# Splitting a weight tile on GpSimd in two instructions instead of eight

## The chip, the cores and the metric

The kernel runs on one core of one Trainium2 chip. The metric is the device time of one execution in microseconds; for the kernel before it is the median of three runs. The engines are named as in the profile: PE is TensorE (PEld its weight loads), DVE is VectorE, ACT is ScalarE, POOL is GpSimd, SP is SyncE, which here only issues transfers. A name with a q (DVEq) is the engine's sequencer: a drain or a wait.

## The reference, cut to what matters

Two transformer-like blocks are applied in turn to 512 tokens of width 1024, in float32:

```python
def first_block(x, mem, ...):
    h = rms_norm(x, pre_norm_g)
    a_u, a_v, sq, sk, sv, mq, z = split(h @ w_in)
    y_a = chunked_spatial_gating(gelu(a_u), gelu(a_v), ...)   # normalizes v over groups of 128
    y_b = sliding_window_attention(sq, sk, sv, sinks, rel_bias)
    mk, mv = split(rms_norm(mem, mem_norm_g) @ w_mem_kv)
    y_c = memory_cross_attention(mq, mk, mv)
    y = concatenate([y_a, y_b, y_c]) * silu(z)
    return x + rms_norm(y @ w_out, post_norm_g)

def second_block(x, ...):
    h = rmsnorm(x, attn_norm)
    q, k, v, iq, ik, iw, z, xbc, dt_raw, gate_a, gate_b = split(h @ w_in)
    q, k = rope(rmsnorm(q)), rope(rmsnorm(k))
    y_attn = dsa_attention(q, k, v, iq, ik, iw)       # keys chosen by an index score, top 128
    xs, bs, cs = split(silu(causal_depthwise_conv(xbc, conv_w, conv_b)))   # 4 taps
    y_ssd = gated_group_rmsnorm(ssd_chunked(xs, dt, A, bs, cs) + d_skip * xs, z)
    merged = sigmoid(gate_a) * (y_attn @ w_attn_branch) + sigmoid(gate_b) * (y_ssd @ w_ssd_branch)
    x = x + merged @ w_out
    return x + hier_moe(rmsnorm(x, ffn_norm), ...)    # 32 experts, two for each token
```

## The kernel before, in words

Every dense product up to the experts is done in three passes, so that it keeps float32 precision: both factors are split into a high part of TensorE's reduced float32 format (`F32R`) and a low part that holds the rest, and TensorE adds high times high, low times high and high times low (`matmul3`, lines 134 to 136). The high and low parts of the activations (`hi`, `lo`) come from ScalarE and VectorE. Those of the weights (`w_hi`, `w_lo`) come from GpSimd.

The weights pass in 76 tiles. A tile is half of the contraction (512 of 1024 rows) by up to 512 columns: 128 partitions by 4 chunks by 512 columns. SyncE loads it into one of two buffers of `stage`; GpSimd splits it into the buffer of the same number of `w_hi` and `w_lo`; TensorE multiplies with it, 48 matmuls for most tiles. GpSimd waits for the load and for TensorE's use of the tile two before (`w_used`); TensorE waits for `w_split`; SyncE loads the tile after next when `w_split` says that `stage` is free. So GpSimd is at most one tile ahead of the one that TensorE works on. Most tiles are 512 columns wide, ten are 256 (one projection of the first block, four of the state-space part) and two are 104.

A split (`split`, line 478) multiplies each of the four chunks by 1.0 into the reduced format (line 482), drains, and subtracts the result from the original (line 485). These eight instructions are all that GpSimd does before the experts; from the routing on it issues gathers and scatters and splits nothing.

The order of work on each engine is written out by hand, one program an engine. Beside the splits run, on VectorE: the normalizations and row scalings (lines 1334, 1498 to 1501), the normalization of v (1395 to 1411), both softmaxes (1457 to 1466, 1612 to 1615), the search for the top 128 keys (1570 to 1589), the normalization and rope of the queries (1536, 1538, 1354 to 1361), the convolution (`convolve`: four scalings, line 1671, and twelve taps, line 1675, for each of six pieces), and the masks of the state-space part (1709 to 1732). PSUM is handed between TensorE and its two readers in turns (`Turns`); `turn_rows` (line 614) and `turn_back` (line 822) are transposes of VectorE's and ScalarE's results on TensorE.

Of the kernel before, what the change touches and what calls it, by code (L numbers as in the profile page):

```python
# [7 lines left out]
F32 = mybir.dt.float32  # L8
F32R = mybir.dt.float32r
ALU = mybir.AluOpType  # L10
# [3 lines left out]
P = 128  # L14
# [4 lines left out]
HALF = KC // 2  # L19
# [67 lines left out]
def pair_of(step):  # L87

    return PAIRS + step // 3 if step % 3 == 2 else 2 * (step // 3) + step % 3
# [49 lines left out]
def program(nc, d, out):  # L139
# [11 lines left out]
    with ExitStack() as ctx:  # L151
        def sb(name, shape, dt=F32):
            return ctx.enter_context(nc.sbuf_tensor(name, shape, dt))

        def sem(name):
            return ctx.enter_context(nc.semaphore(name))
# [5 lines left out]
        unit = sb("unit", [P, 1])  # L162
# [24 lines left out]
        def at(name, kib, shape, dt=F32):  # L187
            size = int(np.prod(shape[1:])) * 4
            assert kib * 1024 + size <= ARENA * 1024, name
            return nc.alloc_sbuf_tensor_at(name, shape, dt, offset=base + int(kib * 1024))  # L190
# [4 lines left out]
        stage = at("stage", 150, [P, 2, HALF, 512])  # L195
        w_hi, w_lo = at("w_hi", 166, [P, 2, HALF, 512], F32R), at("w_lo", 182, [P, 2, HALF, 512], F32R)
# [82 lines left out]
        w_split = sem("w_split")  # L279
# [197 lines left out]
        @block.gpsimd  # L477
        def _(pool):
            def split(b, n):

                for k in range(HALF):
                    nc.gpsimd.tensor_tensor(w_hi[:, b, k, 0:n], stage[:, b, k, 0:n], unit[:].broadcast_to([P, n]), ALU.mult)  # L482
                pool.drain()  # L483
                for k in range(HALF):
                    last = nc.gpsimd.tensor_tensor(w_lo[:, b, k, 0:n], stage[:, b, k, 0:n], w_hi[:, b, k, 0:n].bitcast(F32), ALU.subtract)  # L485
                last.then_inc(w_split, 1)

            def split_job(i, n=512):
                for b in range(2):
                    pool.wait_ge(w_in_sem[b], 32 * i + 32)  # L490
                    pool.wait_ge(w_used, 2 * i + (b - 1))
                    split(b, n)

            nc.gpsimd.memset(unit[:], 1.0)
            pool.drain()
            for b in range(2):
                pool.wait_ge(w_in_sem[b], 32)
                split(b, 512)
            with pool.Fori(1, JOB_MQ) as i:
                split_job(i)  # L500
            split_job(JOB_MQ, 256)
            with pool.Fori(JOB_MQ + 1, JOB_SMALL) as i:
                split_job(i)
            split_job(JOB_SMALL, SMALL)
            with pool.Fori(JOB_SMALL + 1, JOB_Z) as i:
                split_job(i)
            with pool.Fori(JOB_Z, JOB_Z + 4) as i:
                split_job(i, 256)
            with pool.Fori(JOB_Z + 4, JOBS) as i:
                split_job(i)  # L510

            pool.wait_ge(tile_rows, TT + 1)
            for b in (0, 1):
                nc.gpsimd.memset(xg[b][:], 0.0)

            def gather(s):
                q = pair_of(s)
                nc.gpsimd.indirect_dma_start(xg[s % 3][:], None, rows_dram, bass.IndirectOffsetOnAxis(ap=row_u[:, q:q + 1], axis=0),
                                             bounds_check=S - 1, oob_is_err=False).then_inc(xg_in[s % 3], 16)

            def overflow(o):
                for h in range(2):
                    where = bass.IndirectOffsetOnAxis(ap=over_u[:, 2 * o + h:2 * o + h + 1], axis=0)
                    for c, w in ((0, e_gate), (1, e_up)):
                        nc.gpsimd.indirect_dma_start(w_gu[4 + h][:, c].rearrange("p k n -> p (k n)"), None,
                                                     w.rearrange("e (p k) n -> (e p) (k n)", p=P), where,
                                                     bounds_check=N_EXP * P - 1, oob_is_err=False).then_inc(gu_in[4 + h], 16)
                    nc.gpsimd.indirect_dma_start(w_dn[4 + h][:].rearrange("p f n -> p (f n)"), None,
                                                 e_down.rearrange("e (p f) n -> (e p) (f n)", p=P), where,
                                                 bounds_check=N_EXP * P - 1, oob_is_err=False).then_inc(dn_in[4 + h], 16)  # L530

            def scatter(s):
                q = pair_of(s)
                pool.wait_ge(y_ready, s + 1)
                nc.gpsimd.indirect_dma_start(y_dram, bass.IndirectOffsetOnAxis(ap=out_u[:, q:q + 1], axis=0), yg[s % 3][:], None,  # L535
                                             bounds_check=2 * S - 1, oob_is_err=False).then_inc(y_out[s % 3], 16)

            pool.wait_ge(rows_saved, 16)
            pool.wait_ge(table_ready, 1)
            nc.gpsimd.memset(xg[2][:], 0.0)  # L540
            pool.drain()
            for s in range(3):
                gather(s)
            overflow(0)
            for s in range(STEPS):
                if s + 3 < STEPS:
                    pool.wait_ge(turned, s + 1)
                    gather(s + 3)
                if s > 0:
                    if s % 3 == 0:  # L550
                        pool.wait_ge(gu_done, s)
                        pool.wait_ge(dn_done, s)
                        overflow(s // 3)
                    scatter(s - 1)
            scatter(STEPS - 1)
# [1406 lines left out]
```

## Time and profile before

| | us |
|---|---|
| median of 3 runs | 1612.78 (1605.93 to 1613.36) |
| the profiled execution | 1613.36 |
| its span, first to last instruction | 1611.5 |
| TensorE busy | 1401.6 |
| GpSimd busy | 820.7 |
| VectorE busy | 629.2 |
| multiplications of the split (line 482), 304 | 325.2 |
| subtractions of the split (line 485), 304 | 396.9 |
| idle time of GpSimd before line 482, until TensorE | 472.8 |

The profile is of one execution. Busy time of TensorE is modelled, so that 87% does not mean that it runs at its peak. A timeline row gives the start, the length of a run of equal instructions and their count, and in brackets how long the engine had been idle before and what ended that. An instruction's length holds any time in which it stood at its engine without getting on. The granted clock (PEclk) is TensorE's, as a share of full speed.

### The profile page before, as it was taken

The page shows a single profiled execution, that of the slowest core. Times are in us where ns is not written, and L with a number is a line of the kernel's source. Part 1 is how long each engine was busy: PE and PEld are TensorE (multiplying, and loading weights), DVE is VectorE, ACT ScalarE, POOL GpSimd, SP SyncE. Part 2 cuts the span into 40 slices and gives each one's busy share as a digit, 9 for nine tenths or more (in the row PEclk, how much of TensorE's full clock was granted, in tenths as well). Part 3 has the DMA queues.
Part 4 walks back from the last instruction along what each step waited for, and adds up shares of the span by engine and source line. Part 5 has one row for each costly group of instructions (what it writes and reads, how often), then busy time and mean ns, then how long its engine had stood idle before and what let it go on. Part 6 is the DMA issues. An engine that isn't in the chain of part 4 may idle for free.

```text
span 1611.5 us, 18194 instructions
## 1 busy us (share of the span) xinstructions
PE 1401.6 (87%) x7092; PEld 1033.3 (64%) x7092; DVE 629.2 (39%) x937; ACT 375.4 (23%) x724; POOL 820.7 (51%) x712
## 2 busy tenths in 40 slices
PE   5898889589967799898999999989898499999993
PEld 4777777477746578687787888877776333333331
DVE  3131252424878155227656456553321411111112
ACT  3211143311122345101122544241103011111110
POOL 7678704546638500288867433787692122233320
PEclk9899989799978999899999999999998599999997
DMA  5523200132112200024121212352246069999964
GB/s 186 133 66 105 78 27 27 37 119 90 58 47 105 79 1 1 20 85 149 61 83 60 80 40 66 132 221 81 76 165 279 13 266 377 376 372 375 368 238 172
DMA packets 84947, 214.18 MB, mean 133 GB/s; under 512 B 23476, under 2 KB 32388, under 8 KB 71556
## 3 DMA queue, kind: packets, MB, share of 16 engines
q1 hardware_dynamic: 61932, 198.18, 33.2%
q0 software_dynamic: 13824, 8.44, 1.8%
q10 hardware_dynamic: 9112, 6.46, 1.4%
q8 instruction: 56, 0.92, 0.2%
q14 instruction: 23, 0.19, 0.0%
HBM read 254.95 MB, written 25.17 MB: 174 GB/s over the span
## 4 chain that ended last, share of the span: by engine, by line
PE 39%; issue 12%; PEld 11%; DVE 11%; POOL 9%; DVEq 5%; ACT 4%; DMA 3%; POOLq 2%; PEldq 2%; ACTq 1%; SPq 0%
PE ps L935 9%; PE ps L134 5%; POOL w_lo L485 5%; PE ps L947 5%; PE ps L135 5%; PE ps L136 5%; PEld ps L134 4%; PEld ps L135 4%; PEld ps L136 4%; POOL w_hi L482 4%; PE ps L802 2%; PE ps L709 2%; POOLq L483 2%; DVE top L1581 2%; DVEq L1584 2%
## 5 line engine op out<-in xcount | busy, mean ns | idle before, releaser
L482 POOL TENSOR_TENSOR w_hi<-stage,unit 128x512 fp32r<-128x512 f32 (+2 forms) x304 | 325.2, 1100 | 483.8 <-PE ps L136 472.8
L485 POOL TENSOR_TENSOR w_lo<-stage,w_hi 128x512 fp32r<-128x512 f32 (+2 forms) x304 | 396.9, 1336 | 10.8
L134 PE MATMUL ps<-hi,w_hi 128*128 128x512 f32 (+1 forms) x600 | 239.5, 399 | 25.6 <-POOL w_lo L485 10.3
L136 PE MATMUL ps<-lo,w_hi 128*128 128x512 f32 (+1 forms) x600 | 236.9, 395 | 0.0
L135 PE MATMUL ps<-hi,w_lo 128*128 128x512 f32 (+1 forms) x600 | 236.6, 394 | 0.0
L134 PE MATMUL ps<-w_hi,hi 128*128 128x512 f32 (+3 forms) x560 | 200.1, 357 | 15.4 <-POOL w_lo L485 9.3
L135 PE MATMUL ps<-w_hi,lo 128*128 128x512 f32 (+3 forms) x560 | 198.1, 354 | 0.0
L136 PE MATMUL ps<-w_lo,hi 128*128 128x512 f32 (+3 forms) x560 | 197.8, 353 | 0.0
L935 PE MATMUL ps<-w_gu,xT 128*64 128x512 f32 x768 | 173.0, 603 | 4.5 <-DMA w_gu<-w_up,over_u 3.1
L134 PEld LDWEIGHTS ps<-hi,w_hi 128*128 128x128 f32 x600 | 116.3, 194 | 55.6 <-issue 14.4
L136 PEld LDWEIGHTS ps<-lo,w_hi 128*128 128x128 f32 x600 | 116.0, 193 | 24.0
L135 PEld LDWEIGHTS ps<-hi,w_lo 128*128 128x128 f32 x600 | 116.4, 194 | 23.1
L134 PEld LDWEIGHTS ps<-w_hi,hi 128*128 128x128 f32 x560 | 107.8, 193 | 34.6 <-issue 13.5
L1927 DVE TENSOR_TENSOR xT<-ps,ffn_kp 128x1024 f32<-128x1024 f32 x24 | 29.4, 1225 | 252.5 <-PE ps L927 252.5
L935 PEld LDWEIGHTS ps<-w_gu,xT 128*64 128x64 f32 x768 | 55.4, 138 | 104.4 <-issue 100.2
L135 PEld LDWEIGHTS ps<-w_hi,lo 128*128 128x128 f32 x560 | 107.8, 193 | 14.3 <-issue 0.2
L136 PEld LDWEIGHTS ps<-w_lo,hi 128*128 128x128 f32 x560 | 107.7, 192 | 14.5
L947 PE MATMUL ps<-w_dn,actT 128*64 128x512 f32 x384 | 87.6, 598 | 1.0 <-ACT actT L1320 1.0
L535 POOL DMA_INDIRECT y_scratch<-yg,out_u x24 | 24.2, 1007 | 124.5 <-ACT yg L1310 122.3
L995 ACT ACTIVATE pr<-pr,sm 128x256 f32<-128x256 f32 (+3 forms) x80 | 42.7, 534 | 62.6 <-DVE sm L1615 51.0
L947 PEld LDWEIGHTS ps<-w_dn,actT 128*64 128x64 f32 x384 | 25.5, 136 | 45.5 <-issue 41.7
L1675 DVE SCALAR_TENSOR_TENSOR xsT<-cpad,cols,xsT 128x512 f32<-128x512 f32 x48 | 52.6, 1155 | 0.9
(405 smaller groups left out, 1803.0 us busy)
## 6 DMA issues: line engine op xcount, KB each, us to landing
stage<-w_in SPq DMA_DIRECT2D x84, 512.0 KB, 4.5
w_gu<-w_gate SPq DMA_DIRECT2D x32, 1024.0 KB, 12.2
w_gu<-w_up SPq DMA_DIRECT2D x32, 1024.0 KB, 14.5
w_dn<-w_down SPq DMA_DIRECT2D x32, 1024.0 KB, 10.4
stage<-w_out SPq DMA_DIRECT2D x16, 512.0 KB, 4.5
stage<-w_ssd_branch SPq DMA_DIRECT2D x16, 512.0 KB, 4.4
stage<-w_in SPq DMA_DIRECT2D x20, 256.0 KB, 3.0
stage<-w_attn_branch SPq DMA_DIRECT2D x8, 512.0 KB, 4.2
```

The source lines that it names most:

```text
L134: pe.matmul(out, x[0], w[0], start=first, stop=False)
L135: pe.matmul(out, x[1], w[0], start=False, stop=False)
L136: return pe.matmul(out, x[0], w[1], start=False, stop=last)
L482: nc.gpsimd.tensor_tensor(w_hi[:, b, k, 0:n], stage[:, b, k, 0:n], unit[:].broadcast_to([P, n]), ALU.mult)
L483: pool.drain()
L485: last = nc.gpsimd.tensor_tensor(w_lo[:, b, k, 0:n], stage[:, b, k, 0:n], w_hi[:, b, k, 0:n].bitcast(F32), ALU.subtract)
L709: last = pe.matmul(p_v[:, HD * h:HD * (h + 1)], pT(b)[:, h, P * kb:P * (kb + 1)], values(b, h, kb), start=(kb == 0), stop=(kb == nkb(b) - 1))
L802: last = pe.matmul(s[:, i, 0:P * (n + 1)].rearrange("p (t k) -> p t k", k=P), qT2[:, 4 * (g // 2) + i, P * n:P * (n + 1)], kT2[g % 2][g // ...
L935: last = pe.matmul(p_gu[h], xT[:, k, h], w_gu[b][:, :, k, :], start=(k == 0), stop=(k == KC - 1))
L947: last = pe.matmul(p_dn[h, c, :], actT[:, f, h], w_dn[b][:, f, 512 * c:512 * (c + 1)], start=(f == 0), stop=(f == 1))
L995: last = A.activation(dst[:, h, 0:width], src[:, h, 0:width], ACT.Exp, bias=sm[:, 2, k, h:h + 1], accum_out=sm[:, 1, k, h:h + 1])
L1675: V.scalar_tensor_tensor(dst[:, c, :], cpad[:, c, k:k + S], tap(k, c), dst[:, c, :], ALU.mult, ALU.add)
```

## The change

The four multiplications over one chunk each become one over all four chunks, and the four subtractions likewise. The drain between them and the semaphore at the end stay. The factor 1.0 is read through a view that repeats it over chunks and columns.

```diff
             def split(b, n):
 
-                for k in range(HALF):
-                    nc.gpsimd.tensor_tensor(w_hi[:, b, k, 0:n], stage[:, b, k, 0:n], unit[:].broadcast_to([P, n]), ALU.mult)
+                hi_, lo_, whole = w_hi[:, b, :, 0:n], w_lo[:, b, :, 0:n], stage[:, b, :, 0:n]
+                nc.gpsimd.tensor_tensor(hi_, whole, unit[:].unsqueeze(1).broadcast_to([P, HALF, n]), ALU.mult)
                 pool.drain()
-                for k in range(HALF):
-                    last = nc.gpsimd.tensor_tensor(w_lo[:, b, k, 0:n], stage[:, b, k, 0:n], w_hi[:, b, k, 0:n].bitcast(F32), ALU.subtract)
-                last.then_inc(w_split, 1)
+                nc.gpsimd.tensor_tensor(lo_, whole, hi_.bitcast(F32), ALU.subtract).then_inc(w_split, 1)
```

On GpSimd, one pass of the loop over the tiles of 512 columns, that is one tile in each of the two buffers, before:

```order
-L499 ISA
-L491 ISA
-L482 TENSOR_TENSOR w_hi<-stage,unit 128x512 x4
-L485 TENSOR_TENSOR w_lo<-stage,w_hi 128x512 x4
-L482 TENSOR_TENSOR w_hi<-stage,unit 128x512 x4
-L485 TENSOR_TENSOR w_lo<-stage,w_hi 128x512 x4
-L499 REGISTER_ALU
-L499 COMPARE_AND_BRANCH
```

and the same pass on the same engine in the changed kernel:

```order
+L497 ISA
+L489 ISA
+L482 TENSOR_TENSOR w_hi<-stage,unit 128x2048
+L484 TENSOR_TENSOR w_lo<-stage,w_hi 128x2048
+L482 TENSOR_TENSOR w_hi<-stage,unit 128x2048
+L484 TENSOR_TENSOR w_lo<-stage,w_hi 128x2048
+L497 REGISTER_ALU
+L497 COMPARE_AND_BRANCH
```

Four rows of four instructions each are now four single instructions. A tile of 512 columns lies without gaps in its buffer, so the instruction is one row of 2048 elements; narrower tiles keep four rows (128x4x256). Nothing else on any engine is moved; later lines of the file are two lower in number.

## Rows read from the trace of the kernel before

**Rows 1.** The page, part 1: busy us, share of the span, instructions.
```profile
PE 1401.6 (87%) x7092; PEld 1033.3 (64%) x7092; DVE 629.2 (39%) x937; ACT 375.4 (23%) x724; POOL 820.7 (51%) x712
```

**Rows 2.** The waits of TensorE: who for whom, us in total, times, longest.
```profile
PE ps L134 <- POOL w_lo L485: 19.5, 8, 4.2
...
PE ps L780 <- ACTq L1137: 14.7, 2, 12.5
...
PE ps L614 <- DVE qt L1361: 9.3, 1, 9.3
...
PE ps L822 <- ACT xsT L1202: 6.7, 2, 4.4
PE ps L822 <- ACT bT L1202: 5.4, 1, 5.4
```

**Rows 3.** Timeline, GpSimd: start us, us, engine, line, op; [idle before].
```profile
156.28 4.04 POOL L482 TENSOR_TENSOR w_hi<-stage,unit 128x512 fp32r<-128x512 f32 x4 [3.83 <-PE ps L136]
160.45 5.03 POOL L485 TENSOR_TENSOR w_lo<-stage,w_hi 128x512 fp32r<-128x512 f32 x4
...
888.05 2.77 POOL L485 TENSOR_TENSOR w_lo<-stage,w_hi 128x256 fp32r<-128x256 f32 x4
```

**Rows 4.** Timeline, GpSimd, beside the first convolution.
```profile
727.58 4.22 POOL L482 TENSOR_TENSOR w_hi<-stage,unit 128x512 fp32r<-128x512 f32 x4 [1.74 <-PE ps L136]
...
738.93 5.38 POOL L482 TENSOR_TENSOR w_hi<-stage,unit 128x512 fp32r<-128x512 f32 x4 [1.15 <-PE ps L136]
744.46 6.63 POOL L485 TENSOR_TENSOR w_lo<-stage,w_hi 128x512 fp32r<-128x512 f32 x4
```

**Rows 5.** Timeline, VectorE, the convolutions.
```profile
729.48 5.46 DVE L1671 TENSOR_SCALAR bT<-cpad,cols 128x512 f32<-128x512 f32 x4 [12.97 <-ACT cpad L1197]
735.03 18.05 DVE L1675 SCALAR_TENSOR_TENSOR bT<-cpad,cols,bT 128x512 f32<-128x512 f32 x12
...
762.03 9.15 DVE L1675 SCALAR_TENSOR_TENSOR cT<-cpad,cols,cT 128x512 f32<-128x512 f32 x12
...
786.76 18.24 DVE L1675 SCALAR_TENSOR_TENSOR xsT<-cpad,cols,xsT 128x512 f32<-128x512 f32 x12
...
842.65 15.33 DVE L1675 SCALAR_TENSOR_TENSOR xsT<-cpad,cols,xsT 128x512 f32<-128x512 f32 x12
```

**Rows 6.** Timeline, VectorE and GpSimd, 493 to 519.
```profile
493.45 1.45 DVE L1585 TENSOR_SCALAR sel<-score 128x512 f32<-128x512 f32 x1 [0.43 <-issue]
...
500.04 4.54 DVE L1536 TENSOR_TENSOR qt<-qt,st 128x4096 f32<-128x4096 f32 x1
...
517.58 1.74 DVE L1361 TENSOR_TENSOR qt<-qt,rot 128x512 f32<-128x512 f32 x1
...
499.25 12.85 POOL L482 TENSOR_TENSOR w_hi<-stage,unit 128x512 fp32r<-128x512 f32 x4 [1.95 <-PE ps L136]
```

**Rows 7.** Timeline, VectorE and TensorE, the normalization of v.
```profile
107.52 3.28 DVE L1399 TENSOR_TENSOR vt<-vt,st 128x2048 f32<-128x2048 f32 x1
...
115.28 0.50 PE L134 MATMUL ps<-hi,w_hi 128*128 128x512 f32 x1 [2.06 <-POOL w_lo L485]
...
143.43 0.47 PE L134 MATMUL ps<-hi,w_hi 128*128 128x512 f32 x1 [3.92 <-POOL w_lo L485]
```

**Rows 8.** Timeline, GpSimd and VectorE: start of the kernel, start of the first attention.
```profile
11.62 4.92 POOL L482 TENSOR_TENSOR w_hi<-stage,unit 128x512 fp32r<-128x512 f32 x4 [10.78 <-DMA stage<-w_mem_kv]
...
13.04 2.60 DVE L1334 TENSOR_SCALAR xn<-memb,st 128x1024 f32<-128x1024 f32 x2
...
201.57 1.14 DVE L1462 TENSOR_TENSOR sm<-sinks,sm 128x4 f32<-128x4 f32 x1
```

**Rows 9.** Timeline, VectorE, the masks of the fourth chunk.
```profile
1013.17 3.65 DVE L1709 TENSOR_TENSOR decay<-decay,cb 128x1024 f32<-128x1024 f32 x2 [0.77 <-ACT decay L1258]
```

**Rows 10.** Windows: us, busy time by engine, PEclk, DMA share, GB/s.
```profile
457.00:461.00 4.00, 3.95 (x9) 1.42 (x10) 1.81 (x3) 1.88 (x1) 0.00 (x0) 0.50 0.00 0
755.00:759.00 4.00, 3.90 (x19) 3.81 (x20) 2.15 (x2) 1.82 (x2) 3.86 (x4) 0.60 0.10 39
```

## The prediction

> **What bounds the kernel now.** I read the page first. TensorE is busy 87% of the span and GpSimd, whose splitting this change touches, only 51% [rows 1], so GpSimd is at most a local bound. The question is where one of the two ends last. The waits of TensorE say so [rows 2]: in the whole span it waits 19.5 us in 8 pieces for the second half of a split (`w_lo`, line 485), and it waits longer for things that VectorE and ScalarE make: 9.3 us for the rope of the queries (line 1361), 5.4 and 6.7 us before the turning of the convolution's outputs (line 822), which come from VectorE by way of ScalarE.
>
> The next view is the timeline of GpSimd. A tile with nothing beside it costs 4.04 us for the four multiplications, then 5.03 for the four subtractions: with the drain between them 9.2 us from 156.28 to 165.48 [rows 3]. TensorE uses a tile in about 11 us (the splits begin 11.35 us apart, at 727.58 and 738.93, and wait for TensorE [rows 4]). So an undisturbed split has some 2 us to spare, and most of the work of GpSimd is covered.
>
> The third view, the same timeline beside VectorE, shows what disturbs it. Beside the convolution the same eight instructions take 5.38 and 6.63 us [rows 4], and twelve taps of VectorE take 18.05 us (bT) where they take 9.15 with GpSimd idle (cT) [rows 5]: 1.50 against 0.76 each. The clearest case is at 500: VectorE multiplies 4096 elements in 4.54 us, and the four multiplications of GpSimd, 4.04 alone, take 12.85 us [rows 6]. One waits for the whole instruction of the other, in turn. Even a `tensor_tensor` of 4 elements took 1.14 us beside a split [rows 8]. A mere sharing of bandwidth would not stretch that one.
>
> **The change, part by part.** Per tile 8 instructions become 2, for all 76 tiles; the drain, the waits and the semaphores stay.
> *Issue cost.* Subtractions of 512 and of 256 elements take 5.03 and 2.77 us for four [rows 3]; that is 2.2 ns an element, and 0.13 us of each 1.26 is fixed. Merging removes three fixed parts per operation, 0.4 us twice: the multiplication comes to 3.6, the subtraction to 4.6, a tile to 8.4 instead of 9.2. Bounds: nothing saved (4.04 and 5.03, if the cost is by row of the view), and 0.8 saved. I take 0.8, since the two lengths lie on one line.
> *What it gives.* Where TensorE waits for the split, it waits less. The largest place is at 103 to 143. There VectorE normalizes v: its 2048-element subtraction takes 3.28 us (107.52) and such instructions hold up several short ones of GpSimd; TensorE then waits 2.06 and 3.92 us [rows 7]. With one subtraction in place of four, VectorE holds up that tile not at all, and it is ready 3 us before TensorE asks at 113.2 (115.28 - 2.06): the first wait goes. The next two tiles are each held up by one VectorE instruction of some 2 us instead of several, and of the second wait 1.1 remain: -4.8 us. VectorE is later there, but v is wanted only three tile pairs on.
>
> *What it takes.* If the port is held for an instruction, VectorE now gets in once per 3.6 or 4.6 us instead of once per 1.0 to 1.25. That costs where the chain runs through VectorE.
>
> The convolution, first time. Its 16 instructions come at 729.48 [rows 5]; the splits start at 727.58, at 738.93 [rows 4] and, once TensorE frees a buffer again, at 749.9. Alone a tap takes 0.67 us of pitch, the port part of it 0.5, a scale (`tensor_scalar`) about 0.3. Multiplication to 731.2, one scale; subtraction to 736.0; three scales and three taps before 738.93; multiplication to 742.6, one tap, subtraction to 747.7; four taps before 750.1; multiplication to 753.7, one tap; subtraction to 758.8; the last three taps end at 760.6, against 753.08 before (735.03 + 18.05). Nothing covers this: TensorE already waits 5.4 us here [rows 2]. So +7.6.
> The same count for the third and the fifth convolution (786.76 and 842.65 [rows 5]), which also end just before a wait (6.7 us in two [rows 2]), gives +8.4 and +9.4. The second, fourth and sixth have GpSimd idle beside them or slack before their use: 0. Sum +25.4.
>
> The query normalization at 500 [rows 6]. The selection at 493.45 waits for the end of a subtraction (496.3 instead of 494.9), so line 1536 would start at 501.9, wait for a multiplication (502.85) and end at 507.1; the waiting subtraction takes the port to 511.7; line 1538 then runs to 515.95; a multiplication to 519.55, one rope instruction, a subtraction to 524.7, then the five others without a rival to 528.2. Before they ended at 519.32 (517.58 + 1.74), and TensorE had waited 9.3 us for them. +8.9.
>
> The start. VectorE scales the memory rows in two instructions from 13.04 to 15.64 [rows 8]. The multiplication that begins at 11.62 lasts to 15.2, and only then comes the first; the subtraction is next, and the second ends at 20.9; the turning by TensorE starts 5.2 later. 3.5 of that reach the first tile and 1.7 survive the second, whose own wait for its split disappears: +1.7.
> The first attention: two tiny instructions (201.57 and the one before it) behind one subtraction instead of two short ones: +2.1.
> The state-space part: the last two masks of each chunk (1013.17 is the fourth chunk's pair [rows 9]) are what TensorE needs next. For three chunks the tiles are 256 wide, the extra wait 0.6 each; for the fourth, 512 wide, 4.4 us, of which 2.6 are won back at the next tile, which TensorE had waited for: +3.6.
> The remaining places (the output normalization at 300, the tile at 359, the last 170 us before the experts) have gains and losses of 1.5 us and less that cancel: 0. The 370 us of experts hold no split: 0.
>
> *Clock.* After its waits TensorE runs at the lower of its two levels for a time: the granted clock was 0.50 in 457 to 461, behind a wait of 12.5 us [rows 2], and 0.60 in 755 to 759, behind 5.4 us [rows 10]. Four waits grow by 8 to 9 us; 0.8 us more for each, +3.
>
> **Sum.** -4.8 + 25.4 + 8.9 + 1.7 + 2.1 + 3.6 + 3 = +39.9 us on the profiled execution's 1613.36 (its span of 1611.5 and 1.9 around it); that execution lies 0.6 over the median, 1612.78. Predicted: 1653 us.
>
> The Trainium skill ("SBUF — State Buffer", section "Who interferes with whom") says that VectorE and GpSimd share one pair of ports by an exclusive lock, held for the full instruction, and that the one that comes second fully blocks. The rows above agree for instructions of VectorE up to 4.5 us and of GpSimd up to 1.3 us; for one of 4.6 us on GpSimd no row here shows it. By that rule the sum is the one above; without it the sum would be that of the first rival.
>
> **Rivals.**
> *The port is let go inside a long instruction* (between rows of 512, say), so that VectorE gets in as often as now. For it: the longest that GpSimd was ever seen to keep VectorE out is one short instruction, about 1.2 us. Against: VectorE's 4096 elements were one block for GpSimd. Then only the 0.8 us per tile is left, where TensorE waits for `w_lo` (8 waits, 19.5 us [rows 2]): about -1.8 at the start, -2.4 at 103 to 143, three times -0.8 at single tiles: -6.6, 1606 us. It decides as soon as the extra wait of VectorE stays under one short instruction. This is the case on the other side: not slower.
> *The order of turns is kinder than I assume*: VectorE gets in twice where both wait, or the fifth convolution slips its last taps in before the third tile. Its pieces still cost, but most fit the slack: +0 to +15, 1620 us. For it: the counts above hang on half a microsecond in places. Against: strict turns in every stretch that I read.
> *GpSimd itself becomes the bound*: the merged view costs more per element than the short ones, and a tile takes over the 11.35 us that TensorE gives it. A further 1 us for each of some 60 tiles: +100 us altogether, about 1713. Against: the walk through a row is the same and both lengths seen lie on a line.
>
> **Chances.** Forecast (whole-instruction hold) 0.70, own range 1630 to 1672: lower if one convolution escapes and the start and the query part cost half, higher if nothing is saved at issue and each wait is colder. Kinder turns 0.10; let go inside 0.15; GpSimd the bound 0.05. The range of 1605 to 1672 takes in the first two rivals and leaves out the last and the edges of the forecast. Faster or slower by 0.5% is 8 us, about what this measurement can tell from no change. Faster (under 1604.7): 0.05, a third of the let-go case. Same: 0.14, the rest of it and some of the kinder turns. Slower: 0.81.
>
> **What would show it.** Lone multiplications of 3.6 us and subtractions of 4.6. Single taps of VectorE of 4 to 5 us beside them, and the tap groups of bT over 24 us instead of 18.05. TensorE's waits before line 822 up from 12.1 us to some 37, before line 614 for `qt` from 9.3 to 18, and the 19.5 us for `w_lo` down to about half. The forecast is wrong if VectorE's longest tap stays under 2 us; the sum is wrong in size if the taps lengthen but the waits before line 822 do not.

## The result: 1657.5 us, slower by 2.9%

The changed kernel takes 1657.54 us (median of four runs, 1651.18 to 1660.76) against 1611.39 for the kernel before on the same chip: a ratio of 1.0287, 95% interval 1.0243 to 1.0333, so 46 us more. Its profiled execution took 1667.41 us with a span of 1665.6, 6.7 us above the slowest of the four; against the profiled execution of before that is 54 us more.

The page of the changed kernel, busy time of the engines, the two instructions of the split, and the granted clock in 40 slices:

```profile
PE 1411.0 (85%) x7092; PEld 1042.8 (63%) x7092; DVE 716.7 (43%) x937; ACT 375.5 (23%) x724; POOL 715.1 (43%) x256
...
PEclk9899989799987999898988999899999589999997
...
L482 POOL TENSOR_TENSOR w_hi<-stage,unit 128x2048 fp32r<-128x2048 f32 (+2 forms) x76 | 265.6, 3495 | 641.0 <-PE ps L136 631.5
L484 POOL TENSOR_TENSOR w_lo<-stage,w_hi 128x2048 fp32r<-128x2048 f32 (+2 forms) x76 | 350.2, 4608 | 10.8
```

GpSimd is busy 106 us less than before [rows 1], and VectorE, whose 937 instructions are the same, 87 us more. VectorE's extra time is blocked time, and TensorE has to wait for a part of it. The means of 3495 and 4608 ns mix three lengths; a tile of 512 columns alone takes 3.60 and 4.60 us.

The waits of TensorE in the changed kernel, to be read beside [rows 2] (lines from the split on stand two lower than before):

```profile
PE ps L612 <- DVE xn L1332: 27.5, 2, 15.1
PE ps L820 <- ACT xsT L1200: 24.6, 2, 12.8
...
PE ps L612 <- DVE qt L1359: 17.5, 1, 17.5
...
PE ps L820 <- ACT bT L1200: 12.8, 1, 12.8
...
PE ps L857 <- DVE decay L1707: 6.6, 4, 4.5
PE ps L134 <- POOL w_lo L484: 6.6, 4, 3.1
```

The last line is the gain: TensorE waits 6.6 us for the split where it waited 19.5. The others are the loss: 37.4 us before the turning of the convolution's outputs for 12.1 before, 17.5 for the queries for 9.3, and two places that my forecast had small, the start (`xn`) and the masks (`decay`).

How one of these waits comes about is seen in the timeline of the changed kernel beside the first convolution, GpSimd first, then VectorE (compare [rows 4, 5]):

```profile
743.36 3.60 POOL L482 TENSOR_TENSOR w_hi<-stage,unit 128x2048 fp32r<-128x2048 f32 x1 [2.60 <-PE ps L136]
747.10 4.60 POOL L484 TENSOR_TENSOR w_lo<-stage,w_hi 128x2048 fp32r<-128x2048 f32 x1
754.72 3.81 POOL L482 TENSOR_TENSOR w_hi<-stage,unit 128x2048 fp32r<-128x2048 f32 x1 [3.02 <-PE ps L136]
758.67 4.86 POOL L484 TENSOR_TENSOR w_lo<-stage,w_hi 128x2048 fp32r<-128x2048 f32 x1
...
745.27 7.63 DVE L1669 TENSOR_SCALAR bT<-cpad,cols 128x512 f32<-128x512 f32 x4 [4.34 <-ACT cpad L1195]
752.99 21.99 DVE L1673 SCALAR_TENSOR_TENSOR bT<-cpad,cols,bT 128x512 f32<-128x512 f32 x10
```

GpSimd hardly notices: 3.81 and 4.86 us for 3.60 and 4.60. VectorE needs 22 us for ten taps that take 0.75 us each when nothing stands beside them. Each side waits for one instruction of the other, and GpSimd's instruction is now five to six times as long as a tap by itself.

The queries, VectorE and then GpSimd (compare [rows 6]):

```profile
512.97 8.63 DVE L1536 TENSOR_TENSOR qt<-qt,q_g 128x4096 f32<-128x4096 f32 x1
521.67 3.93 DVE L1352 TENSOR_TENSOR rot<-qt,sin 128x512 f32<-128x512 f32 x1
525.53 4.98 DVE L1353 TENSOR_TENSOR rot<-qt,sin 128x512 f32<-128x512 f32 x1
530.58 0.69 DVE L1355 TENSOR_TENSOR qt<-qt,cos 128x512 f32<-128x512 f32 x1
...
508.75 8.57 POOL L484 TENSOR_TENSOR w_lo<-stage,w_hi 128x2048 fp32r<-128x2048 f32 x1
517.28 7.78 POOL L482 TENSOR_TENSOR w_hi<-stage,unit 128x2048 fp32r<-128x2048 f32 x1
525.20 4.76 POOL L484 TENSOR_TENSOR w_lo<-stage,w_hi 128x2048 fp32r<-128x2048 f32 x1
```

An instruction of the rope that takes 0.69 us alone (530.58) takes 3.93 and 4.98 behind a whole multiplication and a whole subtraction.

### The profile page after: what moved, and what is told of

The parts are those of the page before. It is cut to its first block, busy times and chain, and to the rows that moved or that the text cites. A ratio compares the mean times of both kernels' runs of the same rounds, so it can differ in the third digit from the quotient of the medians.

```text
span 1665.6 us, 17738 instructions
## 1 busy us (share of the span) xinstructions
PE 1411.0 (85%) x7092; PEld 1042.8 (63%) x7092; DVE 716.7 (43%) x937; ACT 375.5 (23%) x724; POOL 715.1 (43%) x256
## 4 chain that ended last, share of the span: by engine, by line
PE 33%; PEld 16%; DVE 15%; issue 14%; DVEq 6%; ACT 5%; DMA 4%; PEldq 2%; POOL 2%; POOLq 2%; ACTq 1%; SPq 0%
PE ps L933 9%; PEld ps L134 5%; PEld ps L135 5%; PEld ps L136 5%; PE ps L945 4%; PE ps L134 3%; PE ps L135 3%; PE ps L136 3%; PE ps L800 2%; POOL w_lo L484 2%; DMA w_gu<-w_up,over_u 2%; PE ps L707 2%; PEldq L588 2%; DVE top L1579 2%; POOLq L483 2%
## 5 line engine op out<-in xcount | busy, mean ns | idle before, releaser
L482 POOL TENSOR_TENSOR w_hi<-stage,unit 128x2048 fp32r<-128x2048 f32 (+2 forms) x76 | 265.6, 3495 | 641.0 <-PE ps L136 631.5
L484 POOL TENSOR_TENSOR w_lo<-stage,w_hi 128x2048 fp32r<-128x2048 f32 (+2 forms) x76 | 350.2, 4608 | 10.8
L1673 DVE SCALAR_TENSOR_TENSOR xsT<-cpad,cols,xsT 128x512 f32<-128x512 f32 x48 | 64.8, 1410 | 0.9
## 6 DMA issues: line engine op xcount, KB each, us to landing
w_gu<-w_gate SPq DMA_DIRECT2D x32, 1024.0 KB, 12.1
```

What stands on the lines that cost most here:

```text
L482: nc.gpsimd.tensor_tensor(hi_, whole, unit[:].unsqueeze(1).broadcast_to([P, HALF, n]), ALU.mult)
L484: nc.gpsimd.tensor_tensor(lo_, whole, hi_.bitcast(F32), ALU.subtract).then_inc(w_split, 1)
L1673: V.scalar_tensor_tensor(dst[:, c, :], cpad[:, c, k:k + S], tap(k, c), dst[:, c, :], ALU.mult, ALU.add)
```

## The experiments

All compared runs of one group ran on one chip with the kernel before, whose median was 1611.1, 1610.4 and 1612.3 us in the three groups. In the code, the last argument of `split_job` and `split` is the number of instructions per operation, and `split_job(i, ...)` covers tiles 2i and 2i + 1.

### 1. The convolution alone

Merged in tiles 40 to 51, four instructions per operation everywhere else:

```diff
-            with pool.Fori(JOB_SMALL + 1, JOB_Z) as i:
-                split_job(i)
+            with pool.Fori(11, 20) as i:
+                split_job(i, 512, 4)
+            with pool.Fori(20, 26) as i:
+                split_job(i, 512, 1)
```

> One instruction per operation only in the twelve tiles beside the convolution (tiles 40 to 51), four everywhere else. Theory (whole-instruction hold, taken in turns): TensorE's waits before the turning of the convolution's outputs are 12.8, 12.8 and 11.8 us as in the changed kernel, against 5.4, 4.4 and 2.4 before, +25.4 us, and a colder clock behind each adds about 1 us: some +27 to +29 over the kernel before, about 1639 us. Rival (each merged tile costs a bit more, wherever it is): 12 of 76 tiles carry 12/76 of the 46 us, +7, about 1618 us. Rival (tiles elsewhere prepare the delay): under +20.

Measured: 1634.68 us, ratio 1.0155 (1.0133 to 1.0176), +23.6. Its waits of TensorE from 700 to 910 us:

```profile
PE ps L830 <- ACT xsT L1210: 24.6, 2, 12.8
PE ps L830 <- ACT bT L1210: 12.8, 1, 12.8
```

They are those of the changed kernel to 0.1 us. So 12 of 76 tiles carry half of the loss, and nothing outside them prepares it. The extra wait is 25.3 us. The medians differ by 23.6, but their interval runs from 21 to 28 us, too wide to tell whether a colder clock adds to the waits. The traces tell it: the same matmul ahead of the first convolution's turning starts at 740.05 before and at 734.01 here, the same one behind the third at 867.13 and 888.09, so TensorE loses 27.0 us over the three, 1.7 more than the waits. The clock around the first of them, before and then in the changed kernel (windows as in [rows 10]):

```profile
755.10:761.00 5.90, 5.90 (x28) 5.44 (x29) 4.15 (x4) 1.72 (x1) 5.76 (x5) 0.74 0.05 19
```

```profile
770.70:778.30 7.60, 0.00 (x0) 0.00 (x0) 5.60 (x3) 1.94 (x2) 3.73 (x1) 0.50 0.36 112
778.30:784.40 6.10, 6.07 (x23) 5.50 (x24) 4.25 (x8) 1.74 (x1) 0.00 (x0) 0.50 0.09 33
```

The granted clock is at 0.50 for longer behind the longer wait, but a good part of that (770.7 to 778.3) passes while TensorE still waits and costs nothing.

### 2. The start alone, twice

Merged in tiles 0 to 3 only.

```diff
             for b in range(2):
                 pool.wait_ge(w_in_sem[b], 32)
+                split(b, 512, 1)
+            split_job(1, 512, 1)
+            with pool.Fori(2, 4) as i:
+                split_job(i, 512, 4)
```

> One instruction per operation only in the first four tiles. Theory, amended after the changed kernel's trace (the four row scalings of x go one turn each behind a whole multiplication or subtraction): TensorE waits some 15 and 12 us before the two turnings of rows, +9 to +11 us, about 1621 us. The step as it was forecast: +1.7 us, about 1613 us. Rival (the delay of the start came from elsewhere in the changed kernel, such as the load of the program): no difference, 1611 us.

Measured: 1611.74 us in the median of eleven runs, ratio 1.0026 (1.0003 to 1.0049). In number that is the third case, no difference; neither 1621 nor 1613 came out. The single times say that it is not so simple: six lie from 1607.76 to 1611.74, five from 1615.26 to 1622.80. The profiled execution (1608.68) was one of the first. So the same kernel was profiled once more:

> The kernel with one instruction per operation in the first four tiles only, once more, for its trace: its times fell into two groups, 1608 to 1612 and 1615 to 1623 us. Theory (a race: whether VectorE's row scalings or the multiplication of the third tile takes the port first): an execution over 1615 us shows a wait of some 12 us before the second turning of rows and the third multiplication beginning within 0.3 us of the first scaling; one under 1612 shows 6 us for the four scalings and no wait. Rival (the two groups come from the clock): a slow execution shows no such wait and a granted clock lower by 0.01.

Measured: 1622.93 us. GpSimd and VectorE at the third tile, first in the execution of 1608.68 us:

```profile
31.48 4.00 POOL L483 TENSOR_TENSOR w_hi<-stage,unit 128x2048 fp32r<-128x2048 f32 x1 [4.09 <-PE ps L136]
...
29.94 6.08 DVE L1341 TENSOR_SCALAR xn<-xres,st 128x1024 f32<-128x1024 f32 x4
```

and in that of 1622.93 us:

```profile
29.97 3.60 POOL L483 TENSOR_TENSOR w_hi<-stage,unit 128x2048 fp32r<-128x2048 f32 x1 [2.42 <-PE ps L136]
...
30.07 17.90 DVE L1341 TENSOR_SCALAR xn<-xres,st 128x1024 f32<-128x1024 f32 x4
```

The multiplication of the third tile starts when TensorE frees the buffer. If that is 0.10 us ahead of VectorE's first row scaling, each of the four scalings goes behind one whole instruction of GpSimd, 17.9 us, and TensorE waits 12.5 us for them. If it is 1.5 us behind it, the scalings get in first and the four take 6.1 us. The Trainium skill ("SBUF — State Buffer", section "Who interferes with whom") has this as a rule: issue order, not the shape of the operation, decides who blocks. This pair of executions of one program agrees: a shift of 1.6 us in GpSimd's start against VectorE's decides on a wait of 12.5 us; where between the two the turning point lies was not measured. In the kernel before, where the same four scalings stood beside short instructions, they took 6.3 us in its profiled execution. The changed kernel's profiled execution lost the race (29.97, and 17.84 us for the four scalings).

VectorE comes to its scalings at the same time in both (29.94 and 30.07). What differs is when TensorE frees the buffer. The same matmul of the first tiles in the execution of 1608.68 us and in that of 1622.93:

```profile
24.06 0.41 PE L135 MATMUL ps<-hi,w_lo 128*128 128x256 f32 x1
```

```profile
24.03 0.28 PE L135 MATMUL ps<-hi,w_lo 128*128 128x256 f32 x1
```

TensorE keeps the longer form until 27.3 us in the first, and has the shorter from 24.0 on in the second. So the execution in which TensorE comes to its faster pace some 3.5 us earlier is the one that loses the race. That the two groups come from the clock was the other idea; the wait of 12.5 us contradicts it as it was put, but as far as these two traces show the pace of TensorE at the start sets which group an execution falls into. Why it rises sooner in one was not tried.

### 3. The changed kernel, with GpSimd made to wait at the start

```diff
+            pool.wait_ge(rows_ready, 2)
+            with pool.Fori(1, 4) as i:
+                split_job(i, 512, 1)
```

> The changed kernel with one wait added on GpSimd: it begins the third tile only when VectorE has scaled the four rows of x. Theory: the four scalings then take about 2.5 us in place of 18, TensorE's second wait for them (12.4 us) goes, and the third split, 2.5 us later, is still ready at about 41 us, before TensorE asks at about 43: 10 to 11 us less than the changed kernel, about 1647 us. Rival (GpSimd has no time to give at the start, what VectorE gains TensorE loses waiting for w_lo): 1654 to 1660 us, with a wait of several us for w_lo at the third or fourth tile. Rival (the scalings are slow by themselves): their time stays above 10 us though GpSimd stands.

Measured: 1650.00 us (1649.52 to 1652.97), ratio 1.0249 (1.0229 to 1.027), 7.5 less than the changed kernel, and its runs lie within 3.5 us where the changed kernel's lie 16 apart with the profiled one. The wait on GpSimd and the scalings:

```profile
33.08 3.60 POOL L483 TENSOR_TENSOR w_hi<-stage,unit 128x2048 fp32r<-128x2048 f32 x1 [5.62 <-DVE xn L1341]
...
29.99 2.74 DVE L1341 TENSOR_SCALAR xn<-xres,st 128x1024 f32<-128x1024 f32 x4
```

The scalings take 2.74 us for 17.84, and the whole 12.4 us wait of TensorE is gone, though GpSimd starts 3.1 us later. Not for nothing: at one tile of the start TensorE now waits 2.1 us for `w_lo` (8.6 us in the whole span for 6.6). That the median gains 7.5 and not 10 to 11 fits a race that the changed kernel loses only in part of its executions; for its unprofiled runs that is an inference from their times.

### 4. Two instructions per operation

```diff
+                for k in (0, 2):
+                    nc.gpsimd.tensor_tensor(hi_[:, k:k + 2], whole[:, k:k + 2], unit[:].unsqueeze(1).broadcast_to([P, 2, n]), ALU.mult)
+                pool.drain()
+                for k in (0, 2):
+                    last = nc.gpsimd.tensor_tensor(lo_[:, k:k + 2], whole[:, k:k + 2], hi_[:, k:k + 2].bitcast(F32), ALU.subtract)
+                last.then_inc(w_split, 1)
```

> Two instructions of two chunks each per operation, in all tiles. Theory (strict turns): what counts is how often VectorE gets a turn. Worked through turn by turn for the three convolutions, with 1.9 us for a multiplication and 2.4 for a subtraction of two chunks, their last taps end 8, 9 and 5 us later than with four instructions (merged whole: 7.6, 8.4 and 9.4), since the pauses of GpSimd between tiles shrink; with half the loss elsewhere (start +4, queries +3, first attention and state space +3) and half the gain at the normalization of v (-2.5), about +30 us, 1640. Rival (the loss goes with the length of the hold beyond that of a short instruction, a third of the whole change): +15 us, 1627. Rival (only the full merge touches the chain): within 3 us of 1611.

Measured: 1633.61 us, ratio 1.015 (1.0126 to 1.0174), +22.5, half of the loss of the whole merge and midway between the theory's 30 and the rival's 15. The profiled execution took 1641.62, 30.5 over the median of before, so the total decides nothing between them; the waits do, at the queries and from 700 to 910 us:

```profile
PE ps L615 <- DVE qt L1362: 17.0, 1, 17.0
...
PE ps L823 <- ACT xsT L1203: 19.8, 2, 12.6
PE ps L823 <- ACT bT L1203: 12.6, 1, 12.6
```

Before the turnings that is 12.6, 12.6 and 7.2 us, which is 7.2, 8.2 and 4.8 over before; the count by turns had said 8, 9 and 5. So halving the hold gives back almost nothing at the first two, and 4.6 us at the third. With holds of 1.9 and 2.4 us the pauses of GpSimd beside the first convolution shrink (2.51 and 0.91 us for 3.02 and 2.13), and VectorE still gets one turn for one: what costs is the number of turns times the hold, and here there are more turns. At the queries I was too low (7.7 where I said 3). What halving does give back lies elsewhere: the four scalings of x take 10.33 us for 17.84, and the wait of the fourth chunk (next experiment) is 0.3 us for 4.5.

### 5. The fourth chunk of the state-space part

The changed kernel with four instructions per operation in tiles 60 and 61 only:

```diff
+            with pool.Fori(26, 30) as i:
+                split_job(i, 256, 1)
+            split_job(30, 512, 4)
+            with pool.Fori(31, 38) as i:
+                split_job(i, 512, 1)
```

> One instruction per operation in all tiles but the two (60 and 61) that stand beside the masks of the fourth chunk of the state-space part; those two keep four. Theory: the wait of 4.5 us before line 857 goes, and with it the halved clock in the 15 us after it (64 matmuls 215 ns each in the changed kernel, 13.7 us against 7.3 before), and the wait for w_lo of 2.6 us comes back: 4.5 + 8 - 2.6, about 10 us less than the changed kernel, 1647 us. Rival (the clock falls there because of the time or the heat of what ran before, the wait only happens to stand ahead of it): the 64 matmuls still take 12 us or more, and the gain is 2 us, 1655 us. The race at the start can fall either way; whichever it is, the trace tells and it is taken off.

Measured: 1654.96 us, ratio 1.0222 (1.0176 to 1.0268); the five times are 1638.10, 1640.02 and three from 1654.96 to 1656.28, so the median hangs on the race at the start. Its profiled execution lost that race like the changed kernel's (12.4 us of wait), and those two can be compared: 1656.28 against 1667.41, 11.1 less. The masks, the matmuls behind them and three windows of the changed kernel (us, busy time by engine, granted clock):

```profile
1057.71 9.68 DVE L1707 TENSOR_TENSOR decay<-decay,cb 128x1024 f32<-128x1024 f32 x2 [0.77 <-ACT decay L1256]
...
L857 PE MATMUL ps<-xd,decay 128*128 128x64 f32 x64 | 13.7, 418 | 4.5 <-DVE decay L1707 4.5
...
1060.00:1070.00 10.00, 5.48 (x38) 5.27 (x37) 10.00 (x3) 1.02 (x1) 9.86 (x3) 0.88 0.41 133
1070.00:1080.00 10.00, 10.00 (x49) 10.00 (x48) 3.00 (x1) 0.00 (x0) 7.25 (x2) 0.50 0.21 60
1067.70:1084.70 17.00, 17.00 (x69) 14.93 (x69) 7.59 (x2) 0.00 (x0) 9.55 (x2) 0.50 0.36 122
```

and of this kernel:

```profile
L868 PE MATMUL ps<-xd,decay 128*128 128x64 f32 x64 | 7.3, 275 | 0.3 <-issue 0.3
...
1070.00:1080.00 10.00, 10.00 (x39) 6.96 (x38) 7.31 (x3) 0.00 (x0) 9.86 (x8) 1.00 0.33 107
```

The two masks took 9.68 us for 3.65 before [rows 9], TensorE waited 4.5 us, and then ran at 0.50, the lower level of 1.2 GHz, right through its 64 small matmuls: 13.7 us for 7.3, and the eight behind them 5.5 for 3.7. Without the wait the clock stays at 1.00. The wait of 2.6 us for `w_lo` that was to come back here did not. The third experiment, which has the wait, has the fall too (0.54 in the ten microseconds after it). So the 4.5 us wait costs 4.5 + 8. The median of 1654.96 happens to be what the rival named, but the rival wanted 12 us or more for the 64 matmuls, and they take 7.3.

### 6. Merged only where it can pay

Merged in tiles 0 to 13, 16, 17, 20 to 31, 36 to 39 and 68 to 75, short in the rest, and the wait of experiment 3 at the start:

> One instruction per operation only in the tiles where TensorE waits for the split or VectorE has nothing urgent (0 to 13, 16, 17, 20 to 31, 36 to 39, 68 to 75), four in the rest, and GpSimd starts the third tile only after the four row scalings of x. Theory: none of the waits that grew in the changed kernel grows (5.4, 4.4 and 2.4 us at the convolutions, 9.3 at the queries), and the gains stay: 8 us up to the normalization of v, 1 at tile 22, 1 at the end; 1600 us, ratio 0.993. Rival (the gains belong to the clock or to luck in one execution): 1607 to 1613 us.

Measured: 1603.76 us (1602.71 to 1605.55), ratio 0.9957 (0.9941 to 0.9972), 6.7 faster. The direction holds, the size is 4 us short. Two of them are seen: the wait at the queries is 11.3 us and not 9.3. The merging does have a gain; it is small, and it shows once the losses are left out.

### 7 and 8. Giving VectorE its turn

Twelve waits on GpSimd, ahead of tiles 2, 15, 19, 32, 35, 42, 46, 50, 54, 56, 58 and 60, for what VectorE must finish first; in experiment 7 on the changed kernel, in experiment 8 on the kernel before:

```diff
+            def split_job(i, n, how, hold={}):
                 for b in range(2):
+                    if b in hold:
+                        pool.wait_ge(*hold[b])
...
+            split_job(16, 512, 1, {0: (q_rows, 1)})
+            split_job(21, 512, 1, {0: (conv_out, 1)})
```

> The changed kernel with twelve waits added on GpSimd, so that it leaves the port to VectorE where TensorE waits for VectorE: it starts tile 2 after the row scalings of x, tiles 15 and 35 after most of an attention, tile 19 after the output normalization, tile 32 after the rope of the queries, tiles 42, 46 and 50 after the first, third and fifth convolution, tiles 54, 56, 58 and 60 after the masks of a chunk. Theory: each of these tiles is needed 15 us or more after it could start, so the wait costs nothing; TensorE's waits before the turning of the convolution's outputs go from 12.8, 12.8 and 11.8 to about 0, that for the queries from 17.5 to about 4, the wait and the halved clock of the fourth chunk go (12), and 3 more at the two others: some 67 us less than the changed kernel with the start mended (1650), about 1583 us, ratio 0.983. Rival (GpSimd has no time to give): w_lo becomes the wait at these tiles, 5 us each, and the time stays above 1611.

Measured: 1609.30 us (eleven runs), ratio 0.9994 (0.9983 to 1.0005). That is 48 us less than the changed kernel and level with the kernel before, but 1583 was forecast. Where the rest went, in its waits of TensorE from 700 to 910 us and its second convolution:

```profile
PE ps L134 <- ACTq L1231: 13.0, 1, 13.0
PE ps L846 <- ACT xsT L1226: 12.0, 2, 11.8
PE ps L134 <- POOL w_lo L485: 2.1, 1, 2.1
...
753.65 23.71 DVE L1699 SCALAR_TENSOR_TENSOR cT<-cpad,cols,cT 128x512 f32<-128x512 f32 x12
```

The waits at the first, third and fifth convolution are gone; 2.1 us for `w_lo` stand at the first. But the second, whose taps took 9.15 us before [rows 5], beside a GpSimd that stood idle for all but the last 1.6, takes 23.71 here, since the delayed tiles 43 and 44 now stand beside it, and the fourth takes 23.64, beside tiles 48 and 49. ScalarE hands TensorE what it waits for only after them: 13.0 and 11.8 us. The loss moved to the two that had been free. That a held tile is needed 15 us later was right, and it was not enough.

> The kernel before (four instructions per operation everywhere) with the same twelve waits on GpSimd. Theory (the port is what counts, not the count of instructions): the waits at the convolutions and the queries go here too; what the merging adds is 0.8 us where TensorE waits for w_lo and the 4 us at the normalization of v: about 1592 us, 5 to 10 over the merged one with the waits. Rival (merging is what pays once the turns are arranged): no better than 1605 us.

Measured: 1606.73 us, ratio 0.9977 (0.9964 to 0.9989). It was forecast at 1592 and misses that by 15 us. It is 2.6 us ahead of the merged form with the same waits, little beside their ranges, where the theory had it 5 to 10 us behind. With short instructions the convolutions' waits do go, and 7.7 us for `w_lo` in four pieces take the place of 12.1. In the whole span the waits for `w_lo` are 32.5 us in 13 pieces for 19.5 in 8, the price of holding tiles back that are split the long way.

### 9 and 10. A version that beats both

Merged where VectorE has nothing urgent, short in tiles 14, 15, 30, 31, 34, 35 and 40 to 53, and ten of the waits:

```diff
+            split_job(1, 512, 1, {0: (rows_ready, 2)})
...
+            split_job(9, 512, 1, {1: (tile_rows, 4)})
...
+            split_job(15, 512, 4)
+            split_job(16, 512, 1, {0: (q_rows, 1)})
...
+            split_job(21, 512, 4, {0: (conv_out, 1)})
+            split_job(22, 512, 4)
+            split_job(23, 512, 4, {0: (conv_out, 3)})
+            split_job(24, 512, 4)
+            split_job(25, 512, 4, {0: (conv_out, 5)})
...
+            split_job(30, 512, 1, {0: (m_ready, 16)})
```

> One instruction per operation where VectorE has nothing urgent, four in tiles 14, 15, 30, 31, 34, 35 and 40 to 53, and GpSimd waits for VectorE ahead of tiles 2, 19, 32, 42, 46, 50, 54, 56, 58 and 60. Theory: the gains of the earlier runs add: the start and the normalization of v 7 us against the short form with waits, tile 22 1, the key search 1, the queries 1, the wait for w_lo at 1042 us 2.6, the end 1: 13.5 us less than the 1606.7 of that form, 1593 us, ratio 0.989. Rival (a wait that goes at one place comes back at the next, as the 13 us ahead of the second convolution's read did in the merged form with waits): 1602 us or more, with a wait of over 3 us that none of the earlier traces has.

Measured: 1580.92 us (four runs from 1580.63 to 1581.37, one at 1596.66), ratio 0.9836 (0.9788 to 0.9883): 31 us faster than the kernel before and some 76 faster than the changed one. Its page and its waits:

```profile
PE 1387.5 (88%) x7092; PEld 1022.1 (65%) x7092; DVE 643.6 (41%) x937; ACT 375.4 (24%) x724; POOL 731.1 (46%) x376
...
PE ps L134 <- POOL w_lo L485: 9.3, 4, 3.1
...
PE ps L134 <- POOL w_lo L491: 7.9, 4, 3.1
...
PE ps L640 <- DVE qt L1387: 4.3, 1, 4.3
```

No wait of over 0.3 us for the convolution's outputs is left, that for the queries is 4.3 us for 9.3, VectorE is busy 14 us more than before, not 87. The forecast was 12 us too high, and I can't break those 12 down by runs: TensorE's busy time fell by 14 us at equal work, with a mean granted clock of 0.950 against 0.939, so a part is clock.

> The same without the three waits ahead of tiles 42, 46 and 50. Theory: TensorE's waits before the turning of the convolution's outputs are 5.4, 4.4 and 2.4 us again in place of 3.1, 2.6 and 1.7 for w_lo: 4.7 us more, 1598 us. Rival: the same time as with them.

Measured: 1590.48 us, ratio 0.9874 (0.9841 to 0.9908). The waits of 5.4, 4.4 and 2.4 us are back, 4.8 us more than with the holds; the difference between the two medians is 9.6. About 3 us of the rest lie in one stretch, between the last transposes before the experts and the routing, whose length goes with the clock. Its windows in this kernel and in the kernel before (us, busy time by engine, granted clock):

```profile
1215.00:1231.00 16.00, 15.75 (x88) 15.43 (x88) 2.72 (x4) 4.94 (x7) 0.00 (x0) 0.61 0.33 132
```

```profile
1240.00:1253.00 13.00, 12.82 (x87) 12.22 (x85) 2.73 (x4) 4.16 (x6) 0.00 (x0) 0.76 0.41 163
```

16 us at 0.61 and 13 us at 0.76 for the same 88 matmuls. The changed kernel has the longer form too. What sets which of the two an execution gets was not tried.

## Why the prediction held, and where it did not

Forecast +39.9 us on the profiled execution, measured +46 in the median and +54 in the profiled one. The mechanism held: VectorE is kept out for one whole instruction of GpSimd at each turn. That 1653 comes within 5 us of the median is in part luck: against the profiled execution, to which the steps below belong, the start is 8 us and the state-space part 6 us worse than forecast, and the median has less of the start's loss. "Behind" is how much later than before the same matmul starts. In the order of its steps:

- **Issue cost.** 3.6 and 4.6 us for a lone multiplication and subtraction, 8.4 a tile; measured 3.60, 4.60 and, with the drain, 8.34. A fixed part per instruction and a straight line through two lengths were enough.
- **Normalization of v, -4.8.** The place gained 4.5 us, but not by this working. The first wait (2.06) went; the second kept 2.6 us where 1.1 was forecast, and a piece of 0.5 came new, so the waits fell by 2.9. The other 1.6 is clock, which the step had left out: before, the granted clock was 0.50 behind both waits (116.5 to 119.9 and 143.8 to 147.2), in the changed kernel behind one (149.5 to 152.9).
- **Convolutions, +25.4.** The waits of 13.0, 12.8 and 11.8 us that the counting by turns gives were 12.8, 12.8 and 11.8, and experiment 1 shows that these tiles alone bring them about, for 23.6 us in the median. The twelve taps of the first piece took 23.3 us where over 24 was given as the sign, and one undisturbed tap 0.70 of pitch for 0.67 (8.37 for the twelve of the second piece). Reading the phase of GpSimd's tiles against VectorE's from two timelines, and playing it on turn by turn, was the step that carried the forecast.
- **Queries, +8.9.** 8.2 (17.49 for 9.3). The two instructions of 4096 elements and the first two of the rope were blocked as counted.
- **Start, +1.7.** This step failed. It counted the two row scalings of the memory and left out the four of x, 16 us later. They ran behind whole instructions in the profiled execution: TensorE's second wait was 12.4 us, and some 9.5 of it lasted. In another execution of the same instructions it costs nothing (experiment 2: 0.7 us ahead of before at that point, against 9.4 behind in the one that lost). What was mis-sized is a race, worth 0 or about 10 us. The trace of before does not show it: there the third multiplication started 5.7 us after the first scaling (32.08 and 26.37). It comes from the forecast's own delay of the first turning, which puts the scalings at 30.13, beside that multiplication.
- **First attention, +2.1.** 1.3.
- **State space, +3.6.** The parts were right (0.7 us at each of three chunks for 0.6, 4.5 at the fourth for 4.4, 2.6 won back), the sum was not: the offset grew by 10.1 us, since the clock fell to 0.50 after the 4.5 us wait and took 8 us more (experiment 5).
- **Clock, +3.** I spread it evenly over the four long waits, 0.8 each. At the three of the convolutions it was about right: TensorE falls 27.3 us further behind there (15.8 to 43.1), 2.0 more than the waits, and 1.7 more in experiment 1; at the queries nothing is seen. What the term left out is the wait of 4.5 us in the fourth chunk, which was not on its list and cost 8 us of clock. There the clock falls when the wait is just over (the first of the 64 matmuls starts at 1067.45, the low stretch at 1067.7), so that none of it passes idle, as part of it did in experiment 1.
- **The wait for `w_lo`.** "About half" of 19.5 was too careful: 6.6. Some 2 us of the difference is cover by the longer wait for VectorE at the start; with that mended it is 8.6 (experiment 3).
- **The rivals.** That the port is let go inside a long instruction is refuted by VectorE's single taps of 3.9 to 5.1 us beside GpSimd and by the rope's 3.93 and 4.98. That VectorE is given kinder turns is refuted by the waits at the convolutions. That GpSimd becomes the bound is refuted by its tiles of 8.34 us alone, under the 11.35 that TensorE gives them, and its 641 us of idle time. The rule of the Trainium skill ("SBUF — State Buffer", section "Who interferes with whom"), held for the full instruction, is now shown for 4.6 us on GpSimd's side, where no row of before reached.

## What to carry over

Where VectorE and GpSimd work side by side, the length of GpSimd's instructions is the price of each of VectorE's, so merging instructions on the engine with slack can slow the one without. Price it by turns at each place where VectorE is waited for, not by busy time, and give the long form only to tiles where VectorE is idle or nobody waits for it. A wait on the engine with slack, placed so that the other has the port to itself, goes with it: picked merging with one wait gained 6.7 us (experiment 6), the waits with short instructions 3.7 (experiment 8), picked merging with ten waits 31 (experiment 9). Look at what the delayed work will stand beside, since in experiment 7 the loss only moved.

## What was not expected of the hardware

Waits that grew from 5.4, 4.4 and 2.4 us to about 12 before the convolution's transposes cost 2 us of clock together, and one of 4.5 us before 64 matmuls of 64 columns cost 8. A difference of 1.5 us in when GpSimd starts made 6.1 or 17.9 us of the same four instructions, in two executions of one program, and the one in which TensorE was early to its faster pace came out the slower. And at the first two convolutions two instructions per operation cost what one did: 1.9 and 2.4 us of hold gave waits of 12.6 and 12.6 us, 3.6 and 4.6 gave 12.8 and 12.8.
